# Ten output transfers, bias tables by two split products, and a new order of the first pair of seven products in a three-block transformer kernel

**Profiler page.** How to read it: one execution, slowest core, us unless ns; L and a number is a source line. 1 busy time by engine, 2 the same in 40 slices (tenths; PEclk the granted TensorE clock), 3 DMA queues, 4 the chain that set the end, 5 groups by cost and what they waited for, 6 DMA issues and landing times.

```text
span 1695.7 us, 28394 instructions
## 1 busy us (share of the span) xinstructions
PE 1686.2 (99%) x10031; PEld 1460.5 (86%) x10031; DVE 1131.9 (67%) x2242; ACT 908.9 (54%) x1664; POOL 1021.2 (60%) x1071
## 2 busy tenths in 40 slices
PE   9999999999999999999999999999999999999998
PEld 7778889999888888888989898977777889898988
DVE  6875788887411455667767666777777675757576
ACT  5665658777423444335444444656565454535355
POOL 6543688877554443357575756755554666656666
PEclk9999999999999999999999999999999999999999
DMA  5221333332234322223323233232331243333332
GB/s 196 74 69 63 101 111 115 111 100 88 88 99 143 97 69 84 75 87 112 113 88 112 88 112 91 99 125 85 119 106 50 89 136 100 99 94 106 100 100 75
DMA packets 48523, 168.22 MB, mean 99 GB/s; under 512 B 5216, under 2 KB 6512, under 8 KB 48400
## 3 DMA queue, kind: packets, MB, share of 16 engines
q1 hardware_dynamic: 48112, 166.08, 30.1%
q10 hardware_dynamic: 288, 0.53, 0.1%
HBM read 164.35 MB, written 2.24 MB: 98 GB/s over the span
## 4 chain that ended last, share of the span: by engine, by line
PE 97%; DVE 1%; DMA 1%; ACT 0%; POOL 0%; issue 0%; DVEq 0%; ACTq 0%
PE bank L964 19%; PE bank L883 7%; PE bank L882 7%; PE bank L888 7%; PE bank L1733 6%; PE bank L1742 6%; PE bank L1734 6%; PE bank L1307 3%; PE bank L1315 3%; PE bank L1308 3%; PE bank L982 3%; PE bank L988 3%; PE bank L983 3%; PE bank L1366 2%; PE bank L1357 2%; PE bank L1359 2%
## 5 line engine op out<-in xcount | busy, mean ns | idle before, releaser
L642 POOL TENSOR_TENSOR w_lo<-stage,w_hi 128x256 fp32r<-128x256 f32 x648 | 513.4, 825 | 413.9 <-ACT w_hi L1795 214.4
L1795 ACT ACTIVATE w_hi<-stage 128x1024 fp32r<-128x1024 f32 x162 | 170.5, 1053 | 164.9 <-PE bank L964 50.9
L883 PE MATMUL bank<-xn_lo,w_hi 128*128 128x512 f32 x544 | 211.7, 389 | 0.0
L882 PE MATMUL bank<-xn_hi,w_hi 128*128 128x512 f32 x544 | 211.7, 389 | 0.0
L964 PE MATMUL bank<-xn_hi,w_hi 128*128 128x512 f32 x464 | 188.9, 407 | 0.0
L964 PE MATMUL bank<-xn_lo,w_hi 128*128 128x512 f32 x464 | 181.8, 392 | 0.0
L3487 DVE TENSOR_TENSOR x_space<-x_space,bank 128x256 f32<-128x256 f32 (+1 forms) x217 | 96.9, 455 | 86.5 <-PE bank L1742 84.4
L1742 PE MATMUL bank<-arena 128*128 128x256 f32 x896 | 146.6, 283 | 0.0
L888 PE MATMUL bank<-xn_hi,w_lo 128*128 128x512 f32 x544 | 135.0, 389 | 0.0
L1733 PE MATMUL bank<-arena 128*128 128x256 f32 x512 | 128.8, 283 | 0.0
L1734 PE MATMUL bank<-arena 128*128 128x256 f32 x512 | 128.7, 283 | 0.0
(11 more groups left out here) (512 smaller groups left out, 4355.4 us busy)
## 6 DMA issues: line engine op xcount, KB each, us to landing
stage<-weights SPq DMA_DIRECT2D x185, 512.0 KB, 3.5
stage<-pairs SPq DMA_DIRECT2D x48, 512.0 KB, 3.6
prob<-pairs SPq DMA_DIRECT2D x32, 512.0 KB, 3.5
bias<-table SPq DMA_DIRECT2D x11, 896.0 KB, 6.1
xn_raw<-pairs SPq DMA_DIRECT2D x16, 512.0 KB, 4.2
out<-y SPq DMA_DIRECT2D x8, 256.0 KB, 2.3
x_space<-x_in SPq DMA_DIRECT2D x3, 512.0 KB, 7.3
bias<-swa_table SPq DMA_DIRECT2D x4, 256.0 KB, 3.9
```

Source lines behind the costliest of these rows:

```text
L642: ins = nc.gpsimd.tensor_tensor(w_lo[:, p_, ks], stage[:, p_, ks], w_hi[:, p_, ks].bitcast(F32), ALU.subtract)
L882: pe.matmul(G[p_][:], w_hi[:, p_, k], hi[:, k], start=(first and k == ks[0]), stop=False)
L883: mm = pe.matmul(G[p_][:], w_hi[:, p_, k], lo[:, k], start=False, stop=False)
L1795: act.activation(w_hi[:, p_], stage[:, p_], ACT.Copy).then_inc(hi_ready, 1)
```

**Old kernel.**

- time, median of 3 runs: 1697.9 us (1697.54 to 1698.11)
- the profiled execution's own time: 1697.69 us
- its span: 1695.7 us
- TensorE (PE) busy: 1686.2 us, 99% of the span
- TensorE weight loads (PEld): 1460.5 us, 86%
- VectorE (DVE): 1131.9 us, 67%
- ScalarE (ACT): 908.9 us, 54%
- GpSimd (POOL): 1021.2 us, 60%
- share of TensorE in the chain that ended last: 97%

**Computes.**

```python
# hybrid layer
x = x + jnp.concatenate([o_gla, o_swa], axis=-1) @ w_out
h2 = rms_norm(x, ffn_norm)
u = causal_dwconv(h2 @ w_up, conv_w, conv_b)
a, bval = jnp.split(u, 2, axis=-1)
x = x + (jax.nn.silu(a) * bval) @ w_down
...
# both attention layers add a bias that is looked up by distance
bias = rel_bias[t5_bucket(rel)]          # rel_bias: 32 buckets x 16 heads
logits = q @ k.T + bias
...
# end
out = rms_norm(x, norm_final_g)
```

**Patch.** Three parts. (1) The output leaves in ten transfers in place of eight: in each half the first block and one of the middle go alone, the others in pairs. (2) The bias tables: `rel_bias` is padded to 128 by 128 and split into a high part (ScalarE) and a low part (VectorE); VectorE copies the one-hot table, once its DMA is in, to an fp32r tile; TensorE makes two fp32r products in place of one fp32 product. The split of the low part and the copy stand in VectorE's queue ahead of `add_second(T_OUT, 1, ...)`, which empties the banks of the second half of the output projection. (3) In the first pair of seven products the copies of two PSUM regions by ScalarE (`p1_copied`, `p5_copied`) come earlier, the second to a home of its own, and the operands of `HI_A22` are split ahead of those of `HI_S3`; on VectorE `scaled` comes ahead of a low split, and `c_00(0)` ahead of the next pair's sums.

```diff
@@ -101,13 +101,13 @@
...
     (k, q + d) for q in range(Q_UP)
-    for k, d in [(COPY, 1)] * (q == 0) + [(HI_S3, 0)] + [(HI_A22, 0)] * (q == 0) +
+    for k, d in [(COPY, 1), (HI_A22, 0)] * (q == 0) + [(HI_S3, 0)] +
     [(k, 1) for k in (HI_A11, HI_S1, HI_A12, HI_S2, HI_S4, HI_A22)] + [(COPY, 2)]
...
     (k, q + d) for q in range(Q_UP)
-    for k, d in [(HI_S3, 0)] + [(HI_A22, 0)] * (q == 0) + [(k, 1) for k in (HI_A11, HI_A12, HI_S4, HI_A22)] if q + d < Q_UP]
+    for k, d in [(HI_A22, 0)] * (q == 0) + [(HI_S3, 0)] + [(k, 1) for k in (HI_A11, HI_A12, HI_S4, HI_A22)] if q + d < Q_UP]
 UP_LOW_AT = {kq: i + 1 for i, kq in enumerate(UP_LOW)}
@@ -159,7 +159,7 @@
...
                   ("q_norm", 1), ("k_norm", 1), ("subln", 1), ("sinks", 8), ("lam", 256), ("w_glr", 8 * 16),
-                  ("w_alpha", 256), ("rel_bias", 96)]:
+                  ("w_alpha", 256), ("rel_bias", P)]:
     _cols[_name] = (_n, _n + _w)
@@ -274,6 +274,10 @@
...
 
+        def p5_home(q):
+
+            return up_bank(N_PLAIN + q, 1)[:, HS:S] if q else factor_parts[0][:, 5 * HS:6 * HS]
+
         def conv_acc(i, p_):
@@ -440,7 +444,8 @@
...
 
-        bucket = flat_bias[0:96, 2 * S:3 * S]
+        bucket = v_split[:, 0, 1].rearrange('p t f -> p (t f)')
+        rel_hi, rel_lo = v_split[:, 0, 0, 0], v_split[:, 0, 0, 1]
         table_sb = [flat_bias[0:96, l * S:(l + 1) * S] for l in (3, 4)]
@@ -581,7 +586,7 @@
...
             sp.wait_ge(gla_o, 2)
-            sp.dma_start(flat_bias[0:96, 2 * S:4 * S], buckets).then_inc(buckets_in, 16)
+            sp.dma_start(flat_bias[:, 2 * S:4 * S], buckets).then_inc(buckets_in, 16)
             loads(T_MLP1, T_MLP1 + 4)
@@ -626,10 +631,10 @@
...
             for h in range(2):
-                for k in (0, 2, 6, 4):
-                    sp.wait_ge(*((final_ready, OUT_DVE * h + k + 2) if k < OUT_DVE else (final_pool, (KD - OUT_DVE) * (h + 1))))
-                    sp.dma_start(out[:, 1 - h, k:k + 2], y[:, 1 - h, k:k + 2]).then_inc(out_sent, 16)
-            sp.wait_ge(out_sent, 16 * KD)
+                for a, b in ((0, 1), (1, 3), (6, 8), (3, 5), (5, 6)) if h == 0 else ((0, 1), (1, 3), (3, 5), (6, 8), (5, 6)):
+                    sp.wait_ge(*((final_ready, OUT_DVE * h + b) if b <= OUT_DVE else (final_pool, (KD - OUT_DVE) * (h + 1))))
+                    sp.dma_start(out[:, 1 - h, a:b], y[:, 1 - h, a:b]).then_inc(out_sent, 16)
+            sp.wait_ge(out_sent, 16 * 10)
 
@@ -788,9 +793,9 @@
...
             for q in range(Q_UP):
-                up_low(HI_S3, q)
                 if q == 0:
                     up_low(HI_A22, 0)
+                up_low(HI_S3, q)
                 if q + 1 < Q_UP:
@@ -1318,8 +1323,9 @@
...
             norm(1)
-            pe.wait_ge(buckets_in, 16)
-            pe.matmul(TR[0][0:96], pcol("rel_bias")[0:96], bucket, start=True, stop=True).then_inc(tab_mm, 1)
+            pe.wait_ge(const_ready, 4)
+            pe.matmul(TR[0][:], rel_hi, bucket, start=True, stop=False)
+            pe.matmul(TR[0][:], rel_lo, bucket, start=False, stop=True).then_inc(tab_mm, 1)
             pe.wait_ge(evac[1], T_MLP1 // 2 + WO_HALVES)
@@ -2041,6 +2047,8 @@
...
             split(T_OUT + 5)
+            act.wait_ge(par_in, 16)
+            act.activation(rel_hi, pcol("rel_bias"), ACT.Copy).then_inc(const_ready, 1)
             for d in range(KD):
@@ -2101,10 +2109,11 @@
...
                 act.wait_ge(product_done, N_PROD * q + UP_AT[HI_S1])
-                act.wait_ge(conv_2, 2 * (N_PLAIN + q))
+                if q:
+                    act.wait_ge(conv_2, 2 * (N_PLAIN + q))
                 if q == Q_UP - 1:
                     act.wait_ge(sum_made, N_SUM * q + UP_SUM_LOW[HI_S1])
-                act.activation(up_bank(N_PLAIN + q, 1)[:, HS:S], R5, ACT.Copy).then_inc(up_moved, 1)
+                act.activation(p5_home(q), R5, ACT.Copy).then_inc(up_moved, 1)
 
@@ -2162,12 +2171,13 @@
...
                 if q == 0:
+                    p1_copied(0)
                     conv_0_of(i - 1, 1)
+                    p5_copied(0)
                     up_copy(1)
-                    p1_copied(0)
+                    up_high(HI_A22, 0)
                     up_high(HI_S3, 0)
                     silu(i - 1)
-                    up_high(HI_A22, 0)
                 else:
@@ -2182,7 +2192,8 @@
...
                     f_high(q - EARLY_AT)
-                p5_copied(q)
+                if q:
+                    p5_copied(q)
                 if more:
@@ -2882,6 +2893,10 @@
...
             add_half(T_OUT, 7, 0)
+            dve.wait_ge(const_ready, 2)
+            dve.tensor_tensor(rel_lo, pcol("rel_bias"), rel_hi.bitcast(F32), ALU.subtract).then_inc(const_ready, 1)
+            dve.wait_ge(buckets_in, 16)
+            dve.tensor_copy(bucket, flat_bias[:, 2 * S:3 * S]).then_inc(const_ready, 1)
             add_second(T_OUT, 1, "ffn_norm")
@@ -2993,7 +3008,7 @@
...
                 dve.tensor_tensor(u[:, 0:HS], u3_copy, R2, ALU.add).then_inc(product_added, 1)
-                dve.tensor_tensor(u[:, HS:S], u3_copy, u[:, HS:S], ALU.add).then_inc(product_added, 1)
+                dve.tensor_tensor(u[:, HS:S], u3_copy, p5_home(q), ALU.add).then_inc(product_added, 1)
 
@@ -3022,21 +3037,22 @@
...
             conv(N_PLAIN - 1, 0)
+            scaled(N_PLAIN - 1, 1)
             up_sum_low(0, HI_S2)
-            scaled(N_PLAIN - 1, 1)
             for q in range(Q_UP):
...
                     conv(i - 1, 1)
+                    c_00(0)
                 if more:
...
                     conv(i - 1, 1)
-                c_00(q)
+                    c_00(q)
                 if more:
@@ -3636,7 +3652,7 @@
...
     own = DIL * (np.arange(256) - (P - 1))
-    a = np.zeros((96, 2 * S), np.float32)
+    a = np.zeros((P, 2 * S), np.float32)
     hot, m = one_hot(every), masks(every)
@@ -3746,7 +3762,7 @@
...
     put("w_alpha", np.tile(i["w_alpha2"][0], (8, 1)))
-    rel = np.zeros((96, 96), np.float32)
+    rel = np.zeros((P, P), np.float32)
     for b in range(3):
```

**Estimate beforehand.** The prediction took TensorE, busy 99% of the span, to bound the whole kernel. Its terms, 4.8 + 1.5 - 1.4 - 0.5 = +4.4 us, gave 1702.3 us, range 1698.6 to 1705.2.

**Outcome.** About level: a run takes 0.44% more time than it did.

The changed kernel takes 1705.65 us (median of five runs, 1704.57 to 1706.17) against 1697.9 us for the kernel before: slower by 7.75 us, ratio 1.0044 (95% interval 1.0033 to 1.0056). The profiled execution is the fastest of the five, 1704.57 us with a span of 1702.8 us, 7.1 us longer than before.

What follows compares the result with a forecast made beforehand.

Steps and rivals of the forecast that it cites:

- The stop: Second half of the output projection: VectorE, held by the bucket table's DMA, frees TensorE's bank late, a stop of 4.8 us.
- Running at half clock after the stop: After TensorE's stop at the output projection: the clock falls in so long a stop, a guessed 1.5 us more.
- The table products: Bias-table product: two fp32 passes of 1.02 us together become two products of 0.23 us each, about -0.5 us.
- The ten transfers: Output at the kernel's end: the end is drain, a smaller first transfer only opens it earlier, counted as zero.
- The order of the first pair: First seven products: weight-load waits of 0.51 and 0.85 us for two ScalarE copies go, about -1.4 us.

**Why the prediction was wrong in size and right in its main cause.**

The forecast was 1702.3 us, with a range up to 1705.2; the median of 1705.65 us lies just above it. The direction and the main cause were right, one forecast gain did not come, and the price of the stop was set too low.

**The main cause.** The change makes VectorE wait for the bucket table ahead of the additions that empty the PSUM banks of the output projection, and that table's DMA is issued too late. The issue comes at 177.66 us, behind two loads of weights that wait for their buffer; it lands 4.3 us later. VectorE stands 7.05 us for it; TensorE finds its bank full, stands 4.69 us, and then runs a block at half clock. Put into the kernel before alone, the bias-table part cost 6.5 us (1704.7 against 1698.2 us). With the whole change in place and only this DMA issued ahead of those two loads, the kernel took 1698.68 against 1698.2 us, no measurable difference.

Point by point:

- *The stop, predicted at 4.8 us.* Right. TensorE took up the block 4.9 us later than before (183.78 less a lag of 0.18, against 178.74). In part that is luck, as the errors in its parts cancel: the transfer took 4.3 us and not 4.7, the copy 0.43 and not 0.7, and a VectorE memset of 0.48 us between the copy and the addition was left out.
- *Running at half clock after the stop, guessed at 1.5 us.* Right in the profiled run, by luck: the block after the stop took 4.26 us in place of 2.72, +1.5, but the prediction had no number for how long the clock would stay down. As a price for the other runs it was too small. With the table part alone the clock stayed down longer and the same block took 4.82 us, +2.1. The five runs of the change lie 1.6 us apart and their median is 1.1 us above the profiled one, while the kernel with the early transfer stays within 0.9 us over eleven runs. The mean granted clock of each run points the same way, 0.998 in the two faster of the five and 0.997 in the three slower. That the clock makes all of this spread is still not shown: its course is known for one execution of each kernel, and two of 27 runs of the kernel before lie 1.5 to 1.6 us above their median with the clock at 0.999.
- *The table products, predicted at -0.5 us.* Right: -0.4.
- *The ten transfers, predicted at zero.* Right: alone 1697.94 against 1698.2 us, inside the interval. The queue opened 0.68 us sooner, but the kernel's end did not come sooner: the span is 1695.9 us against 1695.7.
- *The order of the first pair, predicted at -1.4 us.* This step failed. It said that both copies come well before they are needed and counted the two waits of the first pair in full as time won, as if nothing came in their place. Alone, this part took 1698.43 against 1698.2 us; in the profiled run of the whole change TensorE takes 0.6 us longer from the first pair's A11 to the second pair's S4. The waits of the first pair did go, but for 0.21 us. TensorE then ran ahead into the second pair and waited there, 1.64 us with the order alone and 1.65 with the whole change.

Why the gain of the first pair did not last is seen in one copy, that of the S1 product of the second pair. (The seven products of a pair come in the order A11, S1, A12, S2, S4, A22, S3.) It can't be made before a convolution on VectorE, which stands in VectorE's queue behind the additions that end the first pair. Those followed the convolution ahead of them, at 263.48 us before the change; the copy of the S3 product that they also need had ended at 262.97. So it is not that copy that sets the time, but the run of work on VectorE ahead of it. Counted from the last batch of A11 in the first pair, the copy of the S1 product begins 16.0 us in before the change (267.80 against 251.80 us). The new order does not bring it forward: VectorE's first sum for the second pair begins 4.40 us in before the change and 4.47 with the order alone, since an addition of the first pair (`c_00(0)`, 0.42 us) now stands ahead of it. With the order alone that copy begins after 16.6 us; with the last addition made short, after 16.0. So before the change the stops of the first pair cost nothing extra: without them TensorE reaches the copy of the second pair too early by as much. With the order alone and that addition made short, TensorE took 17.50 us from the first pair's A11 to the second pair's S4, against 17.54. The row that showed this was in the trace of the kernel before, where TensorE reached S4 of the second pair with no slack: its last batch came 1.67 us after that of S2, where a product with no wait takes 1.44.

The other 0.6 us of the wait is a cost of the change itself. The earlier copy needs a home in SBUF, so one addition has two inputs there and took 1.07 us in place of 0.42, beside a GpSimd instruction that also works in SBUF. With one input read from PSUM instead, it took 0.43, beside the same GpSimd instruction, and the wait fell from 1.64 to 0.99 us. The Trainium skill ("SBUF — State Buffer", section "Who interferes with whom") says that a VectorE instruction with two SBUF inputs contends with a GpSimd instruction that reads SBUF, and one with at most one such input does not, outside the two-port modes. The traces agree, with 1.07 and 0.43 us for the same addition. The long one ended 0.3 us after the GpSimd instruction, at 265.32 after 265.03 us with the order alone and at 271.13 after 270.83 in the whole change; the same two inputs with GpSimd idle were not tried.

The sum of the prediction was +4.4 us, the median +7.75. By the medians, the late transfer cost 7.3 us (+7.75 us with it, +0.48 with the early one), where the prediction had 4.8 + 1.5 = 6.3; the rest of the change cost 0.5 where it had a gain of 1.9. So about 2.4 of the missing 3.35 us is the gain that did not come and 1.0 the price of the stop. By the profiled run the order of the products makes about 2.0 (+0.6 in place of -1.4), and 1.1 is the distance of the median from that run; the rest is below 0.3.

Left open: what the change is worth with the early transfer and the short addition together was not tried, and neither was the other cure, the copy of the bucket table placed behind the additions that empty the banks.

**What to carry to other kernels.**

A wait on a DMA that is put into an engine's queue holds all that stands behind it, so read where that DMA is issued and when it lands before the wait is placed, and look at the queue of the issuing engine: here the transfer stood behind two loads that wait for a buffer. A stop that a new order removes is a gain only if the engines that feed TensorE come forward too: follow the next copy that TensorE will need, and see how much slack it has. When a copy gets a new home, see which instruction reads it and how many of its inputs now lie in SBUF.

**What the runs showed of the hardware.**

The price of one stop of TensorE is not a constant in these traces. Two kernels with nearly the same stop, 4.69 and 4.58 us, had the granted clock at 0.50 for different stretches: from 183 to 184 until 186 to 187 us in one (the whole change), from 181 to 182 until after 188 us in the other (its table part alone). The first lost 1.5 us in the block that followed, the second 2.1. The Trainium skill ("TensorE: Matmul & The Clock Gate", section "HAM oscillation — how this bites in real kernels") tells of a kernel in which a wait for a DMA between tiles lets the clock fall and the next tile start cold; the traces agree, with 4.26 and 4.82 us for a block that takes 2.72 at full clock.
